# Attention stage of a one-layer hybrid step: context units first, value windows in 2 KB rows, the inverse taken without a diagonal, ACT's copy ahead of the next exponentials

**Profiler page.** How to read it: one execution, slowest core, us unless ns; L and a number is a source line. 1 busy time by engine, 2 the same in 40 slices (tenths; PEclk the granted TensorE clock), 3 DMA queues, 4 the chain that set the end, 5 groups by cost and what they waited for, 6 DMA issues and landing times. The chain is left out here.

```text
span 1899.8 us, 35900 instructions
## 1 busy us (share of the span) xinstructions
PE 1496.1 (79%) x15686; PEld 1251.0 (66%) x15686; DVE 799.5 (42%) x1233; ACT 601.7 (32%) x952; POOL 276.4 (15%) x269
## 2 busy tenths in 40 slices
PE   6599999842888496777839996299999999999940
PEld 1599999831666325666724553199899889988940
DVE  0611442151444244555433335254655555555625
ACT  2511221151455332232221111233544445344411
POOL 0400000001333204322460001300000000000012
PEclk9699999965999798999979996599999999999975
DMA  8300020034222460000024126356666566666526
GB/s 298 91 24 21 23 67 23 8 74 106 61 51 51 174 248 30 4 4 4 4 65 161 57 69 243 68 179 221 244 214 229 211 245 229 224 214 222 187 114 229
DMA packets 131636, 237.17 MB, mean 125 GB/s; under 512 B 31349, under 2 KB 57717, under 8 KB 131477
## 3 DMA queue, kind: packets, MB, share of 16 engines
q1 hardware_dynamic: 117076, 184.50, 29.6%
q0 software_dynamic: 9792, 33.57, 4.7%
q10 hardware_dynamic: 4608, 16.78, 2.2%
HBM read 196.34 MB, written 34.28 MB: 121 GB/s over the span
## 5 line engine op out<-in xcount | busy, mean ns | idle before, releaser
L2319 PE MATMUL psum<-hgT_high,unit_high 128*128 128x256 f32 x1024 | 291.0, 284 | 2.0 <-ACT hgT_high L2229 2.0
L2320 PE MATMUL psum<-hgT_low,unit_high 128*128 128x256 f32 x1024 | 291.0, 284 | 0.0
L2321 PE MATMUL psum<-hgT_high,unit_low 128*128 128x256 f32 x1024 | 290.9, 284 | 0.0
L2274 DVE TENSOR_TENSOR unit_low<-arena,unit_high 128x2048 fp32r<-128x2048 f32 x96 | 214.3, 2288 | 77.9 <-ACT unit_high L2223 77.9
L2319 PEld LDWEIGHTS psum<-hgT_high,unit_high 128*128 128x128 f32 x1024 | 197.8, 193 | 3.0 <-ACT hgT_high L2229 2.4
L2223 ACT CAST unit_high<-arena 128x2048 fp32r<-128x2048 f32 x96 | 177.4, 1917 | 66.8 <-PEq L2646 56.5
L2320 PEld LDWEIGHTS psum<-hgT_low,unit_high 128*128 128x128 f32 x1024 | 197.8, 193 | 0.6
L2321 PEld LDWEIGHTS psum<-hgT_high,unit_low 128*128 128x128 f32 x1024 | 197.8, 193 | 0.0
L589 PE MATMUL psum<-w_high,hT_high 128*128 128x256 f32 (+3 forms) x504 | 143.0, 284 | 11.7 <-DVE w_low L546 11.7
L589 PE MATMUL psum<-w_high,hT_low 128*128 128x256 f32 (+3 forms) x504 | 143.5, 285 | 0.0
L589 PE MATMUL psum<-w_low,hT_high 128*128 128x256 f32 (+3 forms) x504 | 143.2, 284 | 0.0
(11 more groups left out here) (283 smaller groups left out, 2805.1 us busy)
## 6 DMA issues: line engine op xcount, KB each, us to landing
arena<-in_w_gate SPq DMA_DIRECT2D x32, 1024.0 KB, 9.5
arena<-in_w_up SPq DMA_DIRECT2D x32, 1024.0 KB, 5.4
arena<-in_w_down SPq DMA_DIRECT2D x32, 1024.0 KB, 8.2
arena<-in_w_ada SPq DMA_DIRECT2D x12, 2048.0 KB, 10.4
slot_rows<-arena ACTq DMA_DIRECT2D x32, 512.0 KB, 4.5
arena<-in_rpb_table SPq DMA_DIRECT2D x192, 48.0 KB, 2.0
arena<-in_x_sample SPq DMA_DIRECT2D x16, 512.0 KB, 11.9
w_whole<-in_w_in SPq DMA_DIRECT2D x8, 1024.0 KB, 5.3
```

The costliest lines, as they stand in the source:

```text
L2274: nc.vector.tensor_tensor(s.unit_low[j % UNIT_X], s.unit_x[j % UNIT_X], s.unit_high[j % UNIT_H].bitcast(F32), ALU.subtract).then_inc(low_d ...
L2319: nc.tensor.matmul(out, w[0], x[0], start=first, stop=False)
L2320: nc.tensor.matmul(out, w[0], x[1], start=False, stop=False)
L2321: return nc.tensor.matmul(out, w[1], x[0], start=False, stop=last)
```

**Old kernel.**

| | us |
|---|---|
| median of 3 runs | 1899.09 |
| lowest and highest run | 1893.56, 1900.12 |
| profiled execution | 1901.72 |
| its span (first to last instruction) | 1899.8 |
| PE busy / DVE / ACT / POOL | 1496.1 / 799.5 / 601.7 / 276.4 |
| attention stage, first instruction to the next stage's first | 408.7 to 659.7 |

**Reference program.**

```
# context tokens: dense, 128 queries x 128 keys per head
p = softmax(q_ctx @ k_ctx.T / 8);  o = p @ v_ctx
# latent tokens on a 16 x 64 grid; each query sees 8 grid rows x 16 columns (clamped) and 256 cached keys
s_loc = q @ k_window.T / 8 + bias          # learned 2-D relative bias, -inf outside the window
s_ctx = q @ k_cache.T / 8
p = softmax(concat(s_loc, s_ctx));  o = p[:, :n_loc] @ v_window + p[:, n_loc:] @ v_cache
```

**Modification.** It has five parts.

1. The four context units come first, then the 32 latent units in the same order.
2. The windows keep all four head pairs together: 16 DMAs of 256 KB with rows of 2 KB instead of 64 of 64 KB with rows of 512 bytes. The four of one column block are issued behind the table that it goes with, and each column block has a semaphore of its own, for which only the mixes of the first head pair wait.
3. `spread_inverse` and `at_diag` are gone. The matmul that puts the inverses in a row takes the inverse, broadcast over 64 columns, as its stationary operand and the identity as the moving one. It waits for DVE's `invert` itself.
4. POOL has only the tables to prepare, the zeroing after the seventh, and one zero-row DMA behind each of the tables 6 to 19, in place of 14 behind the last unit.
5. ACT runs `turned_out(u)`, `weigh(u+1)`, `inverse_out(u-1)`. DVE runs `invert(u)`, `turned_out(u)`, `mixed_out(u-1)`, `biased_least(u+2)`.

```diff
 def attention_units():
+    out = [(hp, None, None) for hp in range(NA_H // 2)]
     for hp in range(NA_H // 2):
         out += [(hp, r, c) for r in range(2) for c in range(4)]
-        out.append((hp, None, None))
...
-            def load_windows(which, hps):
-                for c in range(4):
-                    for i in range(4):
-                        at = (i % 2) * GRID + WINDOWS[c]
-                        for hp in hps:
-                            src = s.v_tm[at:at + 32, 1 + i // 2:NT:2, hp * P:(hp + 1) * P]
-                            sp.dma_start(s.v_window[i * 32:(i + 1) * 32, hp, c], src).then_inc(windows_in[which], 16)
+            def load_window(c):
+                for i in range(4):
+                    at = (i % 2) * GRID + WINDOWS[c]
+                    sp.dma_start(s.v_window[i * 32:(i + 1) * 32, c], s.v_tm[at:at + 32, 1 + i // 2:NT:2, :]).then_inc(windows_in[c], 16)
...
             load_table(0)
-            load_windows(0, (0,))
+            load_window(0)
             load_table(1)
+            load_window(1)
             load_table(2)
-            load_windows(1, (1, 2, 3))
+            load_window(2)
+            load_window(3)
...
-            def spread_inverse(u):
-                pool.wait_ge(inverse, u + 1)
...
-            for u in range(U):
-                spread_inverse(u)
-                for k in range(PREPARED, len(tables)):
-                    if first_use[k] - 3 == u:
-                        prepare(k)
-            pool.wait_ge(zero_set, 1)
-            for i in range(OVER):
-                pool.dma_start(d["slot_rows"][(N_EXP * CAP) + i * P:(N_EXP * CAP) + (i + 1) * P, :], s.zero_rows).then_inc(rows_zeroed, 16)
+            for k in range(PREPARED, len(tables)):
+                prepare(k)
+                if k == ZERO_AFTER:
+                    for c in range(4):
+                        pool.wait_ge(windows_in[c], 64)
+                    nc.gpsimd.memset(s.zero_rows, 0.0).then_inc(zero_set, 1)
+                    pool.wait_ge(zero_set, 1)
+                i = k - ZERO_AFTER
+                if 0 <= i < OVER:
+                    pool.dma_start(d["slot_rows"][(N_EXP * CAP) + i * P:(N_EXP * CAP) + (i + 1) * P, :], s.zero_rows).then_inc(rows_zeroed, 16)
...
             weigh(0)
-            weigh(1)
             for u in range(U):
                 turned_out(u)
+                if u + 1 < U:
+                    weigh(u + 1)
                 if u >= 1:
                     inverse_out(u - 1)
-                if u + 2 < U:
-                    weigh(u + 2)
...
-            invert(0)
             for u in range(U):
+                invert(u)
                 turned_out(u)
                 if u >= 1:
                     mixed_out(u - 1)
-                if u + 1 < U:
-                    invert(u + 1)
...
-                pe.wait_ge(spread, u + 1)
+                pe.wait_ge(inverse, u + 1)
...
-                if u == 0:
-                    pe.wait_ge(windows_in[0], 16 * 16)
-                if units[u][0] >= 1:
-                    pe.wait_ge(windows_in[1], 16 * 48)
+                if u in table_of and units[u][0] == 0:
+                    pe.wait_ge(windows_in[units[u][2]], 64)
...
-                    nc.tensor.matmul(o[half(h), P:2 * P], s.ones[:, 0:HEAD], s.at_diag[u % 2][:, h, :], start=True, stop=False,
+                    nc.tensor.matmul(o[half(h), P:2 * P], s.at_inv[u % 4][:, h:h + 1].to_broadcast([P, HEAD]), s.ident, start=True, stop=False,
```

More of the change, by code:

```diff
@@ L196, in views @@
     s.mod_late = [view(34400 + 512 * i, 512) for i in range(2)]
-    s.v_window = view(21604, 4 * 16 * P).rearrange("p (a c r d) -> p a c r d", a=4, c=4, r=4)
+    s.v_window = view(21604, 16 * NA_W).rearrange("p (c r d) -> p c r d", c=4, r=4)
     s.weights = [view(7680 + UNIT_W * i, UNIT_W) for i in range(3)]
@@ L203, in views @@
     s.inv_rows = [view(30564 + P * i, P) for i in range(2)]
-    s.at_diag = [view(2560 + 2 * P * i, 2, P) for i in range(2)]
     s.o_naT = view(3072, 4, N_TOK)
@@ L697, in stage_attention @@
     sem = s.sem
-    masks_in, windows_in = [sem(f"masks_in{i}") for i in range(2)], [sem(f"v_windows_in{i}") for i in range(2)]
+    masks_in, windows_in = [sem(f"masks_in{i}") for i in range(2)], [sem(f"v_window_in{i}") for i in range(4)]
     bias_in, bias_ready, zeros_set = [sem(f"bias_in{i}") for i in range(3)], sem("bias_ready"), sem("bias_zeros_set")
@@ L701, in stage_attention @@
     turned, act_out, dve_out = sem("at_turned"), sem("at_act_out"), sem("at_dve_out")
-    inverse, spread, mixed, inverse_read, mixed_read = [sem("at_" + n) for n in ("inverse", "spread", "mixed", "inverse_read", "mixed_read")]
+    inverse, mixed, inverse_read, mixed_read = [sem("at_" + n) for n in ("inverse", "mixed", "inverse_read", "mixed_read")]
     zero_set, rows_zeroed = sem("zero_rows_set"), sem("rows_zeroed")
@@ L716, in stage_attention @@
     last_use = {k: max(u for u in table_of if table_of[u] == k) for k in range(len(tables))}
-    PREPARED = 3
+    PREPARED, ZERO_AFTER = 3, 6
+    assert len(tables) - ZERO_AFTER >= OVER
     def spans(u):
@@ L745, in key_blocks @@
             return [(spans(u)[h][0], s.v_tm[:, 0, cols])]
-        near = [((0, KEYS + PAST)[h] + b * P, s.v_window[:, hp, c, r + b, h * HEAD:(h + 1) * HEAD]) for b in range(3)]
+        near = [((0, KEYS + PAST)[h] + b * P, s.v_window[:, c, r + b, cols]) for b in range(3)]
         return near + [((LOCAL, KEYS)[h] + b * P, s.vc_tm[:, b, cols]) for b in range(PAST // P)]
@@ L774, in _ @@
             load_table(0)
-            load_windows(0, (0,))
+            load_window(0)
             load_table(1)
+            load_window(1)
             load_table(2)
-            load_windows(1, (1, 2, 3))
-            sp.wait_ge(windows_in[0], 16 * 16)
-            sp.wait_ge(windows_in[1], 16 * 48)
+            load_window(2)
+            load_window(3)
+            for c in range(4):
+                sp.wait_ge(windows_in[c], 64)
             for ty in range(3):
@@ L805, in _ @@
                 prepare(k)
-            pool.wait_ge(windows_in[0], 16 * 16)
-            pool.wait_ge(windows_in[1], 16 * 48)
-            nc.gpsimd.memset(s.zero_rows, 0.0).then_inc(zero_set, 1)
-            for u in range(U):
-                spread_inverse(u)
-                for k in range(PREPARED, len(tables)):
-                    if first_use[k] - 3 == u:
-                        prepare(k)
-            pool.wait_ge(zero_set, 1)
-            for i in range(OVER):
-                pool.dma_start(d["slot_rows"][(N_EXP * CAP) + i * P:(N_EXP * CAP) + (i + 1) * P, :], s.zero_rows).then_inc(rows_zeroed, 16)
+            for k in range(PREPARED, len(tables)):
+                prepare(k)
+                if k == ZERO_AFTER:
+                    for c in range(4):
+                        pool.wait_ge(windows_in[c], 64)
[4 more added lines that the diff above has]
+                    pool.dma_start(d["slot_rows"][(N_EXP * CAP) + i * P:(N_EXP * CAP) + (i + 1) * P, :], s.zero_rows).then_inc(rows_zeroed, 16)
             pool.wait_ge(rows_zeroed, 16 * OVER)
```

**Estimate beforehand.** Window DMA issue was taken to bound the start, ACT's order the loop, zero-row DMAs the end. 86.3 us less plus 1 us in the next stage gave 1814.4 as profiled, 1812 at the median; range 1804 to 1830.

**Outcome.** The edit saved 4.2% of the run time.

The changed kernel takes **1817.5 us** (median of 4 runs, 1817.1 to 1819.2), the kernel before 1897.2 in the same comparison (4 runs, 1893.6 to 1900.1). The ratio is 0.958, with a 95% interval of 0.956 to 0.960. The forecast was 1812 with a range of 1804 to 1830: right in sign and range, 5.5 us too low.

A forecast was written before the change was run, and what follows sets the result against it.

The forecast's parts named there:

- The end: Stage end: zero-row DMAs move into the loop; next stage starts about 1 us behind the last engine, before 22.3 us.
- rival D: Stage end: DVE's work keeps POOL from writing zero-row descriptors, so they pile up behind the loop; 1833 us, chance 0.04.
- The loop: Attention loop: ACT's copy ahead of the exponentials makes a latent unit 4.32 us instead of 5.30; 26.5 us gained.
- the DVE ring: Loop: the cycle through DVE's work takes 4.2 us against PE's 4.32, so PE binds by 0.1 to 0.3 us.
- Rival F: Loop: ACT's order doesn't matter, an unseen ring keeps the period at 5.30 us; 1838 us, chance 0.03.
- B: Loop: the DVE ring binds, a late `mixed_out` makes the period 4.6 to 4.7 us; 1821 us, chance 0.12.
- E: Loop: PE stays at 1.2 GHz, a unit takes 8.0 us; 1911 us, chance 0.01.
- The context units: Loop: three context units move out to the front; the rest of the 34.8 us gain beyond the loop's 26.5.
- The start: Stage start: fewer window DMAs bring the fifth latent unit to 447 instead of 476.8; gain 29.8 us, bounds 444 and 452.
- rival C: Start: windows stay at 104 GB/s, landing at 456, fifth latent unit at 466 instead of 447; 1831 us, chance 0.06.
- The next stage: After attention: the next stage starts on a PE that has just been busy; 1 us gained.
- The sum for the stage: Attention stage: start, loop and end together bring the next stage to 573.4 instead of 659.7, 86.3 us less.

The follow-up runs named there:

- run on both halves: Changed kernel with its 16 window DMAs each moving 2 rows of 2 KB on every second of the 128 partitions (wrong tokens); stage 164.0 us.

**Why the prediction was right, and where it was off.**

**The end** was right. From the last latent unit's bias instruction to the next stage I had 8.8 + 1 us; it is 171.3 - 161.9 = 9.4. Before it was 31.5, so the gain is 31.52 - 9.35 = 22.2 us, where the terms give 21.7. That zero rows cost nothing in the loop holds as well (the run with them at the end has the same loop), and rival D, with them kept back by DVE, is out: each was issued in 0.56 to 0.74 us, the first of them beside L850 and L858. The DMA share of the loop is 0.42, forecast about 0.45.

**The loop** was right in its main term: 4.32 us forecast, 4.31 measured, PE without a gap, and the DVE ring just inside. Rival F (another ring), B (DVE's) and E (PE at 1.2 GHz; the granted clock is 1.00) are out. ACT's order is worth 25.0 us by its own run, 26.5 by the sum. The broadcast weight load costs nothing that shows: turn to turn is the same 4.31 with the diagonal and without.

**The context units** came out close, by luck rather than by a reason. I took 34.8 - 26.5 = 8.3 us out of the loop for three of them, a bare difference of two rows with no mechanism behind it. The run that puts them back into the new loop measures 9.6 for the three (3.2 each) and 10.7 for all four. In the expectation of that run I had PE's own work as the price, which was wrong by more than half: behind its own 1.5 us a short unit costs 1.7 of waits, for exponentials and copies of its neighbours that it is too short to cover.

**The start** is the step that failed: forecast 38.3 us from the stage's beginning (447 - 408.7) to the fifth latent unit, measured 43.2. Within it two things were off. I had the second masks issued at 25.3 us; they were at 34.6. The step was "the row of 104 GB/s at a share of 0.41 reads as 254 at full share, so it fits, barely". That division doesn't hold here: at a full share DMAs on 32 partitions moved 208 GB/s, just under the 210 that I needed in the mean, and the mean from 412 to 441 was 176 at a share of 0.83. They land 5.3 us behind the last issue instead of 1.6, and SP's issues stretch meanwhile, so the second table is late as well. The run on both halves has the masks at 25.8 us, so the shape is the whole of the 9 us. The sign that I had set for rival C thus appeared, masks issued after 440 (441.18), but not its size: it had 104 GB/s and the fifth unit 19 us late, and it was 4.9. The other error was in the opposite sense: I let PE at 1.2 GHz bind the fifth unit, 3 us behind the table. PE was at the full clock for much of the stretch (0.78 in the mean), and DVE had nothing left to do from 440.43 on, 33.9 us into the stage; it was the table that bound, 8.6 us behind the masks where I had 10.0. So a delay of 9.3 us at the masks came out as one of 4.9 at the unit, since I had put PE 3.0 us behind the table and the table's own step 1.4 us too long. That is luck.

**After the start**, two steps of 5.33 and 5.56 us come before the 4.31. PE's timeline and the stretch of 10 us around it:

```profile
452.04 0.97 PE L899 MATMUL psum<-arena 64*128 64x384 f32 x1 [8.96 <-DVE arena L858]
```

```profile
450.00:460.00 10.00, 7.96 (x49) 6.02 (x50) 4.40 (x13) 4.57 (x11) 4.57 (x3) 0.62 0.38 89
```

PE had been idle for 8.96 us, and the granted clock behind it is 0.62 in the mean. The run with the diagonal back shows that it is the clock: there PE had no such wait just ahead, the clock from 450 to 460 is 1.00, and the steps are 4.31 at once. I had this cost ahead of the fifth unit and not behind it. From the fifth to the last latent unit it makes 118.7 us, where I had 116.6.

**The next stage** gained nothing. Its first twelve matmuls do take 1.50 us where they took 2.79, but ACT's first copy of its results is 5.8 us behind the stage's beginning in both kernels, behind three table loads of 1.28 us, and its fifth is 18.8 us behind it before and 19.3 now. I had given it 1 us.

The sum for the stage was 86.3 us and it is 79.7. The 6.6 us between them are 4.9 in the start and 2.1 behind it, less 0.4 at the end. Outside the stage 4.8 us went away between the two profiled executions that the edit doesn't explain; 2.2 of them lie before the stage. That the profiled execution took 1817.1 us, only 2.7 more than the 1814.4 of the sum, is luck too: these 4.8 us covered most of what the stage lacked.

**What to carry to other kernels.**

In an engine's list, what frees a buffer for the busiest engine goes ahead of what is only needed later; here undoing that order cost 25 us. A wait for a large transfer that stands at the end of a stage belongs behind work that is not in a hurry for the queue, and short units belong where a wait covers them, not between long ones. Before a DMA rate is scaled up from a busy share, ask which partitions it touches: here those that stayed in one half of the partitions got half the rate.

**What the runs showed of the hardware.**

SBUF-to-SBUF DMAs of 256 KB with rows of 2 KB moved 208 GB/s on 32 partitions and 211 on 64 of one half, and 408 on 64 or 380 on 128 of both, all at a DMA share of 0.98 or more. With the DMA engines busier, the issue instructions themselves took longer: at a share of 0.85 from 414 to 436, in the changed kernel, 0.85 us for such a DMA and up to 5.95 for the eight of a table; at 0.68 from 413 to 434, in the run on both halves, 0.62 and 3.87 to 4.56. Zero-row DMAs issued from POOL in the middle of DVE's work took 0.56 to 0.58 us each behind the first, 0.54 with DVE idle (7.59 / 14).
